# Stage ends of a two-layer hybrid decoder step: later table wait, reordered last FFN block, tree of squares, final scale on ScalarE, gate order

## The edit

- Start: the wait for the tables (cosines, masks, the ones matrix) goes from TensorE's first instruction to the first sum of squares. The loads of x and of the first four weight chunks are issued in another order, and ScalarE takes one small activation before them. The squares go to four tiles and are added as a tree behind the low parts of the chunks.
- The last FFN block becomes gate, up, down of the block before, last down; the last hidden tiles lie in mh and ml. The weights are packed in that order.
- At the end of a layer the squares of quarters of x are made by ScalarE in four tiles and added by VectorE once, as a tree.
- At the very end the gain g_final is multiplied on ScalarE while the last products run, the last quarter of the squares goes straight through TensorE, a small square root is taken ahead, and VectorE multiplies by 1/rms in four wide instructions in place of 16.
- In the mixers the LayerNorm's square root comes behind the retention output's squares, both gate sigmoids come ahead of the silus, and the short convolution is made channel tile by channel tile.

```diff
-    mix_hi=7, mix_lo=7, x_hi=32, x_lo=32, x_added=8, x_sq=4,
+    mix_hi=7, mix_lo=7, x_hi=32, x_lo=32, x_added=5, x_sq=4,
     gate_conv=NBLK, gate_silu=NBLK, h_new=4 * NBLK, h_hi=4 * NBLK, h_lo=4 * NBLK,
 )
-AHEAD = dict(x_hi=KT, x_lo=KT, x_added=4)
+AHEAD = dict(x_hi=KT, x_lo=KT, x_added=1)
...
+        squares = [av, ag, u, e]
...
+            def load_x(i):
                 sync.dma_start(x[:, 4 * i:4 * i + 4, :], x_in[:, 4 * i:4 * i + 4, :]).then_inc(x_loaded[i], 16)
+            def load_raw(i):
                 sync.dma_start(raw[:, i, :], w_in_all[i, :, :]).then_inc(raw_loaded[i], 16)
+            load_x(0)
+            load_raw(0)
+            load_x(1)
+            load_x(2)
+            load_raw(1)
+            load_x(3)
+            load_raw(2)
+            load_raw(3)
             sync.dma_start(tab[:, :], tab_in).then_inc(tab_loaded, 16)
...
+            act.wait_ge(table_in, 1)
+            act.activation(sp[:, 1, 0:1], sp[:, 0, 0:1], ACT.Copy)
             for n in range(4):
                 act.wait_ge(x_loaded[n], 16)
                 for kk in range(4 * n, 4 * n + 4):
                     split_x(kk, lambda t: gains[:, 0, t:t + 1])
-                hi(n)
+                if n % 2 == 0:
+                    hi(n // 2)
             for n in range(4):
-                if n:
-                    on_x_added(n)
-                act.activation(e[:, :, :], x[:, 4 * n:4 * n + 4, :], ACT.Square).then_inc(S["x_sq"].sem, 1)
+                act.activation(squares[n][:, :, :], x[:, 4 * n:4 * n + 4, :], ACT.Square).then_inc(S["x_sq"].sem, 1)
+                if n % 2:
+                    hi(2 + n // 2)
...
-                         (28.5, lambda: store_s(3)), (29.5, h_ln_std), (29.5, h_o8), (30.5, h_ostd),
-                         (31, h_ya), (31, h_dg), (31.5, gate(q, "ga", "ba", "r_sig")), (32, h_s_out),
-                         (32.5, gate(k, "gx", "bx", "i_sig")), (33.5, h_decay), (35, h_bsqrt),
-                         (35.5, h_mix(1, 4, 4, v[:, :, :], "yd", 1)), (37, h_load_fs),
+                         (28.5, lambda: store_s(3)), (29, h_o8), (29, h_ln_std), (30, h_ostd),
+                         (31, gate(q, "ga", "ba", "r_sig")), (32, h_s_out), (32, gate(k, "gx", "bx", "i_sig")),
+                         (32.5, h_ya), (32.5, h_dg), (33, h_decay), (35.5, h_bsqrt),
+                         (36, h_mix(1, 4, 4, v[:, :, :], "yd", 1)), (37, h_load_fs),
...
-                def split_next(kk):
-                    act.wait_ge(pair_empty.sem, pair_empty.at(l, (NBLK - 1) * 8 + kk // 2 + 1))
-                    split_x(kk, gain(2))
-                    if kk % 4 == 3:
-                        on("x_added", l, 4 + kk // 4)
-                        act.activation(e[:, :, :], x[:, kk - 3:kk + 1, :], ACT.Square).then_inc(S["x_sq"].sem, 1)
+                for n in range(24):
+                    hi(l * CHUNKS + G_GATE_LAST * 8 + n)
+                    if n in (1, 3):
+                        hh_of(l, NBLK - 2, 2 + n // 2)
+                    if n == 12:
+                        silu_gate(l, NBLK - 1)
+                    if n in (13, 15, 17, 19):
+                        hh_of(l, NBLK - 1, (n - 13) // 2, mh)
+                last = l + 1 == DEPTH
+                def x_whole(j):
+                    act.wait_ge(pair_empty.sem, pair_empty.at(l, (NBLK - 1) * 8 + j + 1))
+                def square(n, first, tiles):
+                    act.activation(squares[n][:, first:first + tiles, :], x[:, 4 * n + first:4 * n + first + tiles, :],
+                                   ACT.Square).then_inc(S["x_sq"].sem, 1)
+                def scale_final(kk, squared):
+                    act.wait_ge(S["x_sq"].sem, S["x_sq"].at(l + 1, squared))
+                    act.activation(x[:, kk, :], x[:, kk, :], ACT.Copy, scale=gains[:, 2 * DEPTH, kk:kk + 1])\
+                        .then_inc(S["x_hi"].sem, 1)
                 for n in range(12):
-                    if n == 3:
-                        hh_of(l, NBLK - 1, 3)
-                    if n < 8 or l + 1 < DEPTH:
+                    if n < 8 or not last:
                         hi(l * CHUNKS + G_LAST * 8 + n)
-                    if n == 1:
-                        hh_of(l, NBLK - 1, 2)
                     if n == 3:
                         act.dma_start(fs_out[bass.ds(l, 1), :, :].rearrange("a p n -> p (a n)"), flat(dg)).then_inc(fs_stored, 16)
                         act.dma_start(fp_out[bass.ds(l, 1), :, :, :].rearrange("a p m n -> p (a m) n"), fp[:, :, :])\
                             .then_inc(fs_stored, 16)
-                    if n >= 4:
-                        split_next(2 * (n - 4))
-                        split_next(2 * (n - 4) + 1)
+                    j = n - 4
+                    if j >= 0:
+                        x_whole(j)
+                        if not last:
+                            split_x(2 * j, gain(2))
+                            split_x(2 * j + 1, gain(2))
+                            if j % 2:
+                                square(j // 2, 0, 4)
+                        elif j < 6:
+                            if j % 2:
+                                square(j // 2, 0, 4)
+                                for kk in range(2 * j - 2, 2 * j + 2):
+                                    scale_final(kk, j // 2 + 1)
+                        else:
+                            if j == 6:
+                                act.activation(std[:, 0:1], eps_t, ACT.Sqrt)
+                            square(3, 2 * (j - 6), 2)
+                if last:
+                    for kk in range(12, 16):
+                        scale_final(kk, 5)
...
-            pe.wait_ge(tab_loaded, 16)
...
+                    if l == 0:
+                        pe.wait_ge(tab_loaded, 16)
...
+                def products(blk, rh, rl):
+                    down(c0 + (G_DOWN_PREV + blk - (NBLK - 2)) * 8, l * PAIRS + blk * 8, rh, rl,
+                         hidden_ready(l * (4 * NBLK) + blk * 4))
+                with pe.Fori(1, NBLK - 1) as blk:
                     cb = c0 + blk * 24 + (G_LOOP - 3) * 8
                     tb = t0 + blk * 8 + (G_LOOP * 4 - 8)
                     group(cb, tb, xh, xl)
-                    down(cb + 8, l * PAIRS + blk * 8 - 8, hidden_ready(l * (4 * NBLK) + blk * 4 - 4))
+                    down(cb + 8, l * PAIRS + blk * 8 - 8, hh, hl, hidden_ready(l * (4 * NBLK) + blk * 4 - 4))
                     group(cb + 16, tb + 4, xh, xl)
-                down(c0 + G_LAST * 8, l * PAIRS + (NBLK - 1) * 8, hidden_ready(l * (4 * NBLK) + (NBLK - 1) * 4))
-            pe.wait_ge(S["x_added"].sem, S["x_added"].at(DEPTH - 1, 8))
-            pe.matmul(bank[:, 4, 0:T], ones, ssq[:, :], start=True, stop=True).then_inc(final_sum, 1)
+                tb = t0 + TILES - 8
+                group(c0 + G_GATE_LAST * 8, tb, xh, xl)
+                group(c0 + G_UP_LAST * 8, tb + 4, xh, xl)
+                products(NBLK - 2, hh, hl)
+                products(NBLK - 1, mh, ml)
+            pe.wait_ge(S["x_added"].sem, S["x_added"].at(DEPTH - 1, 5))
+            pe.matmul(bank[:, 4, 0:T], ones, ssq[:, :], start=True, stop=False)
+            for n in range(2):
+                pe.wait_ge(S["x_sq"].sem, S["x_sq"].at(DEPTH, 4 + n))
+                for m in range(2 * n, 2 * n + 2):
+                    i = pe.matmul(bank[:, 4, 0:T], ones, squares[3][:, m, :], start=False, stop=(m == 3))
+            i.then_inc(final_sum, 1)
...
+            def fold(l, n):
+                dve.wait_ge(S["x_sq"].sem, S["x_sq"].at(l, n + 1))
+                dve.drain()
+                tt(squares[0][:, :, :], squares[0][:, :, :], squares[n][:, :, :], ALU.add)
+            def sum_folded():
+                s = squares[0]
+                dve.drain()
+                tt(s[:, 0:2, :], s[:, 0:2, :], s[:, 2:4, :], ALU.add)
+                dve.drain()
+                tt(ssq[:, :], s[:, 0, :], s[:, 1, :], ALU.add).then_inc(S["x_added"].sem, 1)
+            def sum_of_quarters(l):
+                fold(l, 1)
+                dve.wait_ge(S["x_sq"].sem, S["x_sq"].at(l, 4))
+                tt(squares[2][:, :, :], squares[2][:, :, :], squares[3][:, :, :], ALU.add)
+                dve.drain()
+                tt(squares[0][:, :, :], squares[0][:, :, :], squares[2][:, :, :], ALU.add)
+                sum_folded()
+            dve.memset(sp[:, 0, 0:1], 1.0).then_inc(table_in, 1)
             dve.wait_ge(gains_loaded, 16)
             for n in range(4):
                 dve.wait_ge(x_loaded[n], 16)
                 for kk in range(4 * n, 4 * n + 4):
                     split_x(-1, KT, kk, lambda t: gains[:, 0, t:t + 1])
-                lows(0, n)
-            for n in range(4):
-                add_squares(n, 0)
+                if n % 2 == 0:
+                    lows(0, n // 2)
+            lows(0, 2, 3)
+            sum_of_quarters(0)
...
-                         31: [head_inverse(0, 1)], 32: [lambda: mix_lo(0, 0, 4, av[:, :, :]), head_gate, head_inverse(2)],
```

(112 more changed lines are left out.)

## The computation

```python
def hybrid_layer(x, pos, st, wl):
    h = rmsnorm(x, g_mix)
    a_v, a_g, b_b, b_c, b_x, c_g, c_x, d_q, d_k, d_v, d_g = jnp.split(h @ w_in, N_PROJ, axis=-1)   # 2048 -> 11 * 512
    y_a, new_conv_a = causal_dwconv(a_v * jax.nn.sigmoid(a_g), conv_a, w_conv_a)       # width 31
    y_a = jax.nn.silu(layernorm(y_a, ln_a_g, ln_a_b))
    y_b, new_conv_b = causal_dwconv(b_c * b_x, conv_b, w_conv_b)                       # width 3
    y_b = b_b * y_b
    xr, new_conv_c = causal_dwconv(c_x, conv_c, w_conv_c)                              # width 4
    r = sigmoid(xr @ w_gate_a + b_gate_a); ig = sigmoid(xr @ w_gate_x + b_gate_x)      # per head
    h_seq, new_h = rglru(xr, r, ig, lru_lambda, lru_h)
    y_c = h_seq * jax.nn.gelu(c_g)
    o, new_s = retention(rope(q), rope(k) * RET_HEAD_DIM ** -0.5, v, ret_s)
    y_d = jax.nn.silu(d_g) * (o * lax.rsqrt(jnp.mean(o * o, axis=-1, keepdims=True) + EPS))
    x = x + jnp.concatenate([y_a, y_b, y_c, y_d], axis=-1) @ w_out                     # 2048 -> 2048
    h2 = rmsnorm(x, g_ffn)
    gpre, new_conv_ffn = causal_dwconv(h2 @ w_ffn_gate, conv_ffn, w_conv_ffn)          # 2048 -> 5632
    return x + (jax.nn.silu(gpre) * (h2 @ w_ffn_up)) @ w_ffn_down, new_states
# run_trunk: both layers, then rmsnorm(x, g_final)
```

## Baseline

| | us |
|---|---|
| median of 3 runs | 2381.73 |
| the profiled execution | 2379.15 |
| its span | 2377.4 |
| PE busy (share of the span) | 2320.9 (98%) |
| DVE busy | 1699.1 (71%) |
| ACT busy | 1004.1 (42%) |
| stretch 340 to 1150 us: PE busy, matmuls | 810.00, x6700 |
| ACT table-loading instruction (L313, L463) | 1.28 |

### Profiler output for the unedited kernel

One profiled execution on the slowest core, in us unless ns is written; L12 is line 12 of the kernel. 1 busy time (PEld: TensorE's weight loads), 2 busy tenths in 40 slices (PEclk: granted clock), 3 DMA queues, 4 the chain that ended last, 5 costly groups with the idle time before them and its releaser, 6 DMA issues.

```text
span 2377.4 us, 48600 instructions
## 1 busy us (share of the span) xinstructions
PE 2320.9 (98%) x18842; PEld 2302.1 (97%) x18842; DVE 1699.1 (71%) x2616; ACT 1004.1 (42%) x1095; POOL 0.2 (0%) x4
## 2 busy tenths in 40 slices
PE   7999999999999999999999999999999999999996
PEld 7998999999999999999999989999999999999995
DVE  6897766766676666666669968667666666666666
ACT  5433644444334344434444345444444434344443
POOL 0000000000000000000000000000000000000000
PEclk9999999999999999999999999999999999999998
DMA  7554465555555555555465545655555555555552
GB/s 253 194 172 161 151 191 184 178 184 179 182 179 177 185 180 182 180 182 179 158 198 195 165 142 168 190 177 186 186 178 184 177 183 178 184 178 183 178 182 94
DMA packets 118823, 424.22 MB, mean 178 GB/s; under 512 B 15456, under 2 KB 15712, under 8 KB 118752
## 3 DMA queue, kind: packets, MB, share of 16 engines
q1 hardware_dynamic: 111312, 405.80, 51.6%
q10 hardware_dynamic: 7440, 17.44, 2.1%
HBM read 413.71 MB, written 9.48 MB: 178 GB/s over the span
## 4 chain that ended last, share of the span: by engine, by line
PE 94%; DVE 2%; ACT 1%; issue 1%; DVEq 1%; DMA 0%; SPq 0%; ACTq 0%
PE bank L480 31%; PE bank L481 30%; PE bank L482 30%; PE bank L582 1%; ACT wh L193 1%; PE bank L589 1%; DMA tab<-in_tables 0%; DVE wl L712 0%; PE bank L600 0%; PE bank L617 0%; DVE x L1129 0%; DVE xl L706 0%; DVEq L998 0%; PE bank L608 0%; PE bank L548 0%
## 5 line engine op out<-in xcount | busy, mean ns | idle before, releaser
L480 PE MATMUL bank<-xh,wh 128*128 128x264 f32 x4224 | 1209.2, 286 | 20.4 <-DMA tab<-in_tables 16.2
L712 DVE TENSOR_TENSOR wl<-raw,wh 128x1024 fp32r<-128x1024 f32 x768 | 939.1, 1223 | 385.0 <-ACT wh L427 224.4
L481 PE MATMUL bank<-xl,wh 128*128 128x264 f32 x4224 | 1202.4, 285 | 0.0
L482 PE MATMUL bank<-xh,wl 128*128 128x264 f32 x4224 | 1201.6, 284 | 0.0
L427 ACT ACTIVATE wh<-raw 128x1024 fp32r<-128x1024 f32 x480 | 509.4, 1061 | 827.2 <-PE bank L482 827.2
L480 PEld LDWEIGHTS bank<-xh,wh 128*128 128x128 f32 x4224 | 801.5, 190 | 27.4 <-DMA tab<-in_tables 16.2
L481 PEld LDWEIGHTS bank<-xl,wh 128*128 128x128 f32 x4224 | 801.8, 190 | 0.5
L482 PEld LDWEIGHTS bank<-xh,wl 128*128 128x128 f32 x4224 | 797.6, 189 | 0.0
L193 ACT ACTIVATE wh<-raw 128x1024 fp32r<-128x1024 f32 x288 | 303.8, 1059 | 444.9 <-PE bank L482 439.2
L480 PE MATMUL bank<-hh,wh 128*128 128x264 f32 x1408 | 400.0, 284 | 7.2 <-DVE hl L1064 6.6
L482 PE MATMUL bank<-hh,wl 128*128 128x264 f32 x1408 | 401.4, 285 | 0.0
(11 more groups left out here) (187 smaller groups left out, 1029.9 us busy)
## 6 DMA issues: line engine op xcount, KB each, us to landing
raw<-in_weights SPq DMA_DIRECT2D x768, 512.0 KB, 3.3
x<-in_x_in SPq DMA_DIRECT2D x4, 528.0 KB, 6.7
out_y<-x ACTq DMA_DIRECT2D x4, 528.0 KB, 2.9
s_own<-in_ret_state ACTq DMA_DIRECT2D x4, 512.0 KB, 4.6
k<-in_ret_state ACTq DMA_DIRECT2D x4, 512.0 KB, 4.8
out_new_ret_sample<-s_own ACTq DMA_DIRECT2D x4, 512.0 KB, 2.8
out_new_ret_sample<-k ACTq DMA_DIRECT2D x4, 512.0 KB, 2.9
dg<-in_ffn_state ACTq DMA_DIRECT2D x2, 528.0 KB, 5.0
```

Source lines behind the costliest of these rows:

```text
L480: pe.matmul(out, w_hi, rh, start=first, stop=False)
L481: pe.matmul(out, w_hi, rl, start=False, stop=False)
L482: return pe.matmul(out, w_lo, rh, start=False, stop=last)
L712: tt(wl[:, i, :], raw[:, i, :], wh[:, i, :].bitcast(F32), ALU.subtract).then_inc(lo_made, 1)
```

## Timing with the edit

Faster: a run takes 0.94% less time than it did.

The changed kernel takes 2359.81 us (median of 4 runs, 2358.45 to 2361.02), against 2381.6 us before (4 runs, 2379.4 to 2383.91). The ratio is 0.9906, 95% interval 0.9894 to 0.9918: 21.8 us faster where about 32 were forecast. The profiled execution took 2359.69 us; its span is 2357.9 us.

What follows compares the result with a forecast made beforehand. TensorE bounds the kernel mid-stage (0.121 us per matmul); where stages meet it waits for other engines' small work. Savings 3 + 10 + 4.7 + 8.5 + 7 = 33 us, less 1 to 2, gave about 2350 us, range 2342 to 2359.

Steps and rivals of the forecast that it cites:

- Start: At the kernel's start: without the wait for the tables until 16.2 us, TensorE can begin near 8 us; 3 us saved.
- Layer boundary: Where the layers meet: the reorder and the squares taken out of VectorE's queue should give back 10 us.
- The same wait in the second layer: FFN end of layer 2: the wait for the last low hidden tile, with its slow clock, is worth 4.7 us.
- Tail: From the last addition to the span's end: 21.5 us become 14.5, 7 saved.
- The parts that the forecast named: In the tail: no serial squares (about 3 us), no 1.28 us table load, four multiplications of 1.3 us instead of 16.
- Mixers: Around the gates: TensorE is idle 4.3 of 34 us, a little more behind; both layers together should give 8.5 us.
- Less 1 to 2 us for new lags of VectorE: Taken off the sum: VectorE's queue per pair of the last down stage is as long as TensorE's; 1 to 2 us.
- The way in which the time would end on the other side: At every stage: longer VectorE chains starve the weight ring and keep the clock low, ending at 2388 us; slower 0.01.

## Afterwards

### Why the prediction was right in its ends of stages and wrong in the mixers

The kernel became 21.8 us faster (2381.6 to 2359.81 us), and the main cause is that TensorE no longer drains at the ends of the FFN: the two stretches that hold them became 13.5 and 5.1 us shorter. Putting the order of the last FFN block back alone made the changed kernel 9.5 us slower (2369.31 us), putting the serial squares of the layer boundary back alone 6.3 us (2366.13 us). Why it is not the 32 us of the forecast lies in the mixers: with their old order alone put back, the changed kernel took 2353.73 us, 6.1 less.

- *Start, 3 us saved of the 16.2 waited for the tables: right at first, half of it kept.* The first product behind the sum of squares starts at 27.2 us in place of 30.4. TensorE begins at 9.3 us but waits for the following chunks. Right behind, a dozen matmuls take 0.22 us each in place of 0.12, which took 1.3 us back: the stretch from there to the transposes of the retention took 111.7 us against 110.4. No run has the old start alone; this is read from the two traces.
- *Layer boundary, 10 us for the reorder and the squares together: right in kind, too small.* It gave 13.5 us. With the serial squares put back alone it grew by 7.2 us: TensorE waited four times, 3.4 us, and its clock fell behind that, as VectorE is busy there for 20.6 of 22 us (1172 to 1194) even without them. With the order put back alone it grew by 3.6 us. The remaining 2.7 us are of neither alone, and a fall of the clock accounts for some 2.5 of them. In the kernel before, it fell to 0.61 behind the wait for the last hidden tile, which comes ahead of the first serial sum; with the order alone put back, the same wait left it at 1.00 in the first layer and was followed by 0.66 in the second, whose end grew by some 6 us. So the 3.6 us are partly luck of the clock, and which half is worth more at the boundary stays open.
- *The same wait in the second layer, 4.7 us: right.* 5.1 us from the FFN's sum of squares to the last product.
- *Tail, 21.5 to 14.5 us: right in the total.* It is 14.3 us, 7.2 less from the last product on. The parts that the forecast named come to 6.3 us (3, 1.3 and 2), and it took 7 for them. From the last product to the reciprocal (rs) 5.2 us went, in place of 4.3; the multiplications took 2.4 us less, in place of 2. The tail wasn't put back alone either, but its chain in the changed kernel has the parts that were summed, the square root without its table load and wide multiplications:

```profile
2347.37 0.38 ACT std L506
2347.77 1.80 DVE rs L1224
2349.65 1.26 DVE x L1228
```

- *Mixers, 8.5 us saved: this is the step that failed.* The waits at the gates went as said: 4.6 us a layer, 1.3 at the head sums and 3.3 at the second gate. But the sum ended there, and the stretch behind grew by 7.5 us in the first layer and 8.2 in the second, so the mixers lost some 6 us where 8.5 were to be won. The work that had stood in the gates' way was not removed; it was moved to where another batch already stood. The silus (5.4 us of ScalarE with their table load) came to stand one chunk ahead of the decay (6.9 us), and TensorE waited 2.4 us for the next chunk and then ran at the lower clock. With the decay two chunks later, one number in a list, the kernel took 2350.3 us, 9.5 less. The second stall, 2.6 to 3.7 us a layer, is VectorE's: the recurrence came later and next to the convolution. With the recurrence and the convolution back at their old tiles and in the old form on top of the late decay, the kernel took 2346.17 us. By the stretches, about half of that gain is the placement, and half that the convolution tile by tile takes 6.2 us where tap by tap takes 4.6, as tile by tile each of the three steps of a tile waits for the one ahead and tap by tap four tiles go between two waits.
- *What the new order at the gates is worth by itself* is shown by that last kernel: it is 7.6 us faster than the one with all of the old mixers (2353.73 us). So nearly all of the 8.5 us could be had; the forecast left out what the moved work costs where it is put down.
- *Less 1 to 2 us for new lags of VectorE: put in the wrong place.* The forecast tied them to the last down stage, where TensorE waits for nothing in the changed kernel. The mixers' term had nothing taken off. The way in which the time would end on the other side did name recurrence plus convolution in one tile starving the ring, which is the second stall; it was held to be a rare case. The first stall, ScalarE's, stood nowhere. It needed a count of each engine's work between chunks along the new lists. In tiles 36 to 39 VectorE has some 28 us of work (8 low parts 9.8, the tiles themselves 3.4, convolution 6.2, recurrence 5.6, low parts of the mix and samples 3.5) while TensorE needs 23 for its 8 chunks. The ring has to bear the difference, and with the recurrence next to a tile of the convolution it ran empty.

The Trainium skill, ScalarE: Activation LUTs, section "What ACT_TABLE_LOAD costs", gives about 1283 ns for a table load and 1380 ns of drain, 2.66 us for each switch to another set. The trace agrees with the first: each load takes 1.28 us. It doesn't show the second here: the high part ends at 252.05 us, the load stands from 252.07 to 253.35, and the silu starts at 253.37, so a switch costs 1.3 us and the measurement decides.

### What to carry to other kernels

When a ring of weights is fed by an engine that also has small work to do, count that engine's time between two chunks along the list, not its share of the span: ScalarE was 43% busy in the changed kernel and made TensorE wait. Mending one wait by moving a batch is worth what it says only if the batch isn't set down beside another; here a distance of two chunks was worth 9.5 us (2359.81 to 2350.3 us). At a stage's end, look for serial sums in the queue of the engine that feeds the next stage: here direct waits of 3.4 us cost 7.2.

### What the runs showed that was not expected

The stretch from the first outer products of the sample states to the head sums holds the same work of TensorE in all kernels; only the order of ScalarE's list at its end differs. In the two layers it took 53.9 and 55.4 us before, 54.2 and 54.1 in the changed kernel, 57.4 and 52.7 with the decay late, 51.1 and 57.4 with the FFN order put back. So up to 6 us of a total come from where the falls of the clock lie, and kernels 3 us apart are better told from one another by the stretches than by their totals.

One and the same wait of 3.3 us left the clock at 1.00 in one kernel and 0.61 in another. The Trainium skill, TensorE: Matmul & The Clock Gate, section "What's actually happening", has the default as the throttled state, which activity releases, and says that the point of the change varies from run to run. The traces fit this in so far as the clock fell in stretches of small products without any wait (16 matmuls from 186 to 191 us in the changed kernel, at 0.61). Each kernel left one trace, so no run here shows how the point moves between executions of one kernel.
